# One gate group per table tile instead of two per pair of tiles, in a two-layer encoder kernel

**Profiler page.** One profiled execution on the slowest core, in us unless ns is written; L12 is line 12 of the kernel. 1 busy time (PEld: TensorE's weight loads), 2 busy tenths in 40 slices (PEclk: granted clock), 3 DMA queues, 4 the chain that ended last, 5 costly groups with the idle time before them and its releaser, 6 DMA issues.

```text
span 1871.5 us, 38820 instructions
## 1 busy us (share of the span) xinstructions
PE 1843.8 (99%) x11090; PEld 1591.0 (85%) x11090; DVE 1381.0 (74%) x3018; ACT 1170.2 (63%) x2296; POOL 754.7 (40%) x586
## 2 busy tenths in 40 slices
PE   7999999999999999999999999999999999999998
PEld 6889888888888888778888998888888888888886
DVE  6864998888887666776647559987888966666666
ACT  5754666777776555555566446667777765555554
POOL 6551998677770000010063439967777500000000
PEclk9999999999999999999999999999999999999999
DMA  6345555444445575555542545554444455555554
GB/s 217 101 134 160 180 191 191 158 154 146 148 146 180 191 243 206 185 180 186 193 143 76 169 155 188 185 188 162 146 148 145 150 187 196 195 191 191 193 195 150
DMA packets 90500, 320.04 MB, mean 171 GB/s; under 512 B 10304, under 2 KB 11072, under 8 KB 90176
## 3 DMA queue, kind: packets, MB, share of 16 engines
q1 hardware_dynamic: 90432, 319.20, 49.9%
HBM read 318.11 MB, written 1.05 MB: 171 GB/s over the span
## 4 chain that ended last, share of the span: by engine, by line
PE 93%; DVE 3%; ACT 1%; issue 1%; POOL 1%; DMA 0%; SPq 0%; POOLq 0%; DVEq 0%; ACTq 0%
PE ps L919 26%; PE ps L921 13%; PE ps L994 12%; PE ps L996 12%; PE ps L997 12%; PE ps L941 5%; PE ps L892 2%; PE ps L890 2%; PE ps L895 2%; ACT work L1146 1%; PE ps L906 1%; PE ps L605 0%; PE ps L800 0%; PE ps L744 0%; POOL tab_lo L1431 0%
## 5 line engine op out<-in xcount | busy, mean ns | idle before, releaser
L919 PE MATMUL ps<-x_hl,tab_hi 128*128 128x512 f32 x2048 | 725.9, 399 | 0.0
L1492 POOL TENSOR_TENSOR tab_lo<-raw,tab_hi 128x512 fp32r<-128x512 f32 x448 | 575.2, 1298 | 254.6 <-ACT tab_hi L1272 167.0
L921 PE MATMUL ps<-x_hl,tab_lo 128*128 128x256 f32 x2048 | 571.4, 279 | 0.0
L2071 DVE TENSOR_TENSOR tab_lo<-raw,tab_hi 128x512 fp32r<-128x512 f32 x512 | 356.1, 697 | 256.2 <-ACT tab_hi L1384 254.7
L919 PEld LDWEIGHTS ps<-x_hl,tab_hi 128*128 128x128 f32 x2048 | 384.4, 188 | 89.8 <-DVE tab_lo L1965 0.3
L1272 ACT ACTIVATE tab_hi<-raw 128x512 fp32r<-128x512 f32 x504 | 316.0, 630 | 196.5 <-PE ps L921 195.5
L994 PE MATMUL ps<-tab_lo,w_hi 128*128 128x512 f32 x1024 | 399.4, 390 | 0.7 <-DVE w_lo L2111 0.7
L996 PE MATMUL ps<-tab_hi,w_hi 128*128 128x512 f32 x1024 | 398.5, 389 | 0.0
L997 PE MATMUL ps<-tab_hi,w_lo 128*128 128x512 f32 x1024 | 398.4, 389 | 0.0
L921 PEld LDWEIGHTS ps<-x_hl,tab_lo 128*128 128x128 f32 x2048 | 386.0, 188 | 0.0
L1384 ACT ACTIVATE tab_hi<-raw 128x512 fp32r<-128x512 f32 x512 | 320.2, 625 | 92.9 <-PE ps L997 92.2
(11 more groups left out here) (226 smaller groups left out, 2327.5 us busy)
## 6 DMA issues: line engine op xcount, KB each, us to landing
raw<-tab_u SPq DMA_DIRECT2D x256, 512.0 KB, 3.2
raw<-tab_v SPq DMA_DIRECT2D x256, 512.0 KB, 3.2
raw<-w_proj SPq DMA_DIRECT2D x64, 512.0 KB, 3.6
raw<-w_proj SPq DMA_DIRECT2D x16, 384.0 KB, 3.1
work<-cdft SPq DMA_DIRECT2D x8, 256.0 KB, 5.9
work<-sub_keys SPq DMA_DIRECT2D x2, 1024.0 KB, 4.9
work<-pmat SPq DMA_DIRECT2D x4, 304.0 KB, 5.2
x<-x_in SPq DMA_DIRECT2D x2, 512.0 KB, 3.8
```

Source lines behind the costliest of these rows:

```text
L919: mm(ps[:, s, :], hi, x_hl[:, 4 * h + k, :, :].rearrange("p a t -> p (a t)"), start=(h + k == 0), stop=False, skip_group_check=True)
L921: last = mm(ps[:, s, 0:256], lo, x_hi[:, 4 * h + k, :], start=False, stop=(h + k == 4), skip_group_check=True)
L1492: tt(half(tab_lo, s, h), half(raw, s, h), half(tab_hi, s, h).bitcast(F32), ALU.subtract).then_inc(lo_pool.sem, 1)
L2071: v.tensor_tensor(half(tab_lo, s, h), half(raw, s, h), half(tab_hi, s, h).bitcast(F32), ALU.subtract).then_inc(lo_dve.sem, 1)
```

**Starting point.**

- time, median of 3 runs: 1873.75 us (1873.26 to 1875.16)
- the profiled execution: 1873.26 us, its span 1871.5 us
- busy share of the span: PE, PEld, DVE, ACT, POOL: 99%, 85%, 74%, 63%, 40%
- share of PE in the chain that ended last: 93%
- granted clock of TensorE, mean: 0.998
- 400 to 450 us (gate stage of layer 1), busy of 50 us: PE, DVE, ACT, POOL: 50.00, 44.07, 37.25, 36.12

**Computes.**

```python
def peer(x, w_query, sub_keys, u_tab, v_tab):
    ...
    idx = jnp.take_along_axis(cand_idx, pos, axis=-1)   # 128 picks for each of 256 tokens
    g = jax.nn.softmax(best, axis=-1)
    def block(args):
        xb, ib, gb = args
        ue = jnp.take(u_tab, ib, axis=0)
        a = jax.nn.gelu(jnp.einsum('thkd,td->thk', ue, xb).astype(jnp.float32), approximate=False)
        ve = jnp.take(v_tab, ib, axis=0)
        return jnp.einsum('thk,thkd->td', (gb * a).astype(ve.dtype), ve)
...
def long_conv(u, kf, bias):
    L = u.shape[1]
    uf = jnp.fft.rfft(u, n=2 * L, axis=1)
    y = jnp.fft.irfft(uf * kf[None], n=2 * L, axis=1)[:, :L]
    return y + u * bias
...
def reference(x, ...):
    for l in range(2):
        ...                                             # projections, attention, Hyena, FNet, output
        x = x + peer(rmsnorm(x, norm2_g[l]), ...)
    return rmsnorm(x, final_g)
```

**Patch.** On TensorE, a group of gates follows each u tile; it was two groups behind each second tile. VectorE takes one group in each step: the rows of the next group, then in turn a pair's sum with the odd group's columns, or the pair's gating, and then the weighing of this group. The gating of a pair comes later in that order, and the weighing behind it. ScalarE's distances and one-hot columns are moved between its other work. At the start of the stage the sum of pair 27 now comes ahead of the first group's one-hot rows, and at the end some work moves into the tail. In `hyena_multiply` all four products go to SBUF, and one `link` of two is gone.

```diff
@@ TensorE
                         u_tile(i, s, lo_pool, LO_G)
-                        if s % 2:
-                            gates(i, s - 1, first)
-                            gates(i, s, first)
+                        gates(i, s, first)
@@ ScalarE
                 def gate_quad(i):
+                    distances(i, 0, False)
+                    gelu_of_sums(i * 2 - 2, 0)
                     u_upper(i, 0)
-                    gelu_of_sums(i * 2 - 2, 0)
+                    one_hot_i(i, 0, False)
                     u_upper(i, 1)
                     keep_part(i * 2 - 1, 2)
-                    distances(i, 0, False)
-                    one_hot_i(i, 0, False)
+                    distances(i, 2, False)
+                    gelu_of_sums(i * 2 - 1, 2)
                     u_upper(i, 2)
-                    gelu_of_sums(i * 2 - 1, 2)
+                    one_hot_i(i, 2, False)
                     u_upper(i, 3)
                     keep_part(i * 2, 0)
-                    distances(i, 2, False)
-                    one_hot_i(i, 2, False)
...
                 gelu(GATE0 // 2 - 1, 2)
+                distances(GATE0 // 4, 2, True)
                 u_upper(GATE0 // 4, 2)
+                one_hot_i(GATE0 // 4, 2, True)
                 u_upper(GATE0 // 4, 3)
                 keep_part(GATE0 // 2, 0)
-                distances(GATE0 // 4, 2, True)
-                one_hot_i(GATE0 // 4, 2, True)
@@ VectorE, hyena_multiply
                     v.tensor_tensor(prod[:, 0, :, :], re, spec[:, 0:2, o, :], ALU.mult)
+                    v.tensor_tensor(prod[:, 1, :, :], im, spec[:, 2:4, o, :], ALU.mult)
+                    v.tensor_tensor(prod[:, 2, :, :], re, spec[:, 2:4, o, :], ALU.mult)
                     link(v.tensor_tensor(prod[:, 3, :, :], im, spec[:, 0:2, o, :], ALU.mult))
-                    v.tensor_tensor(im, im, spec[:, 2:4, o, :], ALU.mult)
-                    link(v.tensor_tensor(re, re, spec[:, 2:4, o, :], ALU.mult))
-                    v.tensor_tensor(y_spec[:, 0, :, :], prod[:, 0, :, :], im, ALU.subtract)
-                    v.tensor_tensor(y_spec[:, 1, :, :], re, prod[:, 3, :, :], ALU.add)\
+                    v.tensor_tensor(y_spec[:, 0, :, :], prod[:, 0, :, :], prod[:, 1, :, :], ALU.subtract)
+                    v.tensor_tensor(y_spec[:, 1, :, :], prod[:, 2, :, :], prod[:, 3, :, :], ALU.add)\
                         .then_inc(y_spec_done.sem, 1)
@@ VectorE, gate stage
                 for s in (2, 3):
                     u_lower_early(EARLY // 4 + 1, s)
+                sum_pair(GATE0 // 2 - 1, 2)
                 settled(dve)
...
-                def gate_step(i, s, following):
-                    n = i * 4 + s - GATE0
-                    if following:
-                        dve.wait_ge(*at(gates_ready, l, n + 1))
-                        hot_rows(n + 2, 0)
-                        dve.wait_ge(*at(gates_ready, l, n + 2))
-                        hot_rows(n + 3, 1)
-                        hot_columns(n + 3)
-                    sum_pair(i * 2 + s // 2, s)
-                    weigh_group(n, 4)
-                    weigh_group(n + 1, 5)
-                    gate_pair(i * 2 + s // 2, s, n + 2)
-                    dve.wait_ge(*at(gated, l, i * 2 + s // 2 + 1 - GATE0 // 2))
-
-                def gate_quad(i, last=False):
-                    gate_step(i, 0, True)
-                    if last:
-                        for s in range(2):
-                            for h in range(2):
-                                u_lower_half(i + 1, s, h)
-                    gate_step(i, 2, not last)
+                def gate_quad(i, first=False, last=False):
+                    for s in range(4):
+                        n = i * 4 + s - GATE0
+                        if not (last and s == 3):
+                            if not (first and s == 0):
+                                dve.wait_ge(*at(gates_ready, l, n))
+                            hot_rows(n + 1, (s + 1) % 2)
+                            if s == 2:
+                                sum_pair(i * 2, 0)
+                            elif s == 0 and not first:
+                                sum_pair(i * 2 - 1, 2)
+                            if s % 2 == 0:
+                                hot_columns(n + 1)
+                        if s == 1 and not first:
+                            gate_pair(i * 2 - 1, 2, n)
+                            dve.wait_ge(*at(gated, l, i * 2 - GATE0 // 2))
+                        if s == 3:
+                            gate_pair(i * 2, 0, n)
+                            dve.wait_ge(*at(gated, l, i * 2 + 1 - GATE0 // 2))
+                        if last and s == 3:
+                            u_lower_half(i + 1, 0, 0)
+                            u_lower_half(i + 1, 0, 1)
+                        weigh_group(n, 4 + s % 2)
 
                 hot_rows(0, 0)
-                hot_rows(1, 1)
-                hot_columns(1)
-                sum_pair(GATE0 // 2 - 1, 2)
                 dve.wait_ge(*at(gelu_done, l, GATE0 // 2))
                 dve.wait_ge(*at(unit_set, l, 3))
-                gate_quad(GATE0 // 4)
+                gate_quad(GATE0 // 4, first=True)
@@ VectorE, tail_quad
-                            if s >= 2 or not first:
+                            if s or not first:
                                 u_lower_half(i, s, h)
-                        if s == 3 or s == 1 and not first:
+                        if s % 2:
                             sum_pair(i * 2 + s // 2 - 1, (3 - s))
-                        elif s % 2 == 0 and not first:
+                        elif s or not first:
                             gate_pair(i * 2 + s // 2 - 2, s, GROUPS)
```

**Effect.** Change in run time: +0.81%.

The changed kernel takes 1889.03 us (median of 4 runs, 1888.13 to 1890.45) against 1874.45 us for the kernel before beside it, also 4 runs. The ratio is 1.0081, 95% interval 1.0065 to 1.0097: slower by 14.6 us. The profiled execution has a span of 1889.1 us where before had 1871.5. Of these 17.6 us some are chance: the profiled execution of before (1873.26 us) was its fastest, and that of after took 1890.94 us, above the median.

What follows compares the result with a forecast made beforehand. TensorE (PE) was taken to bound the kernel where the change acts. 1873.75 + 5.1 (borders) + 3.2 (first-block stalls) - 0.4 (spectral product) = about 1881.6 us; predicted 1881.5 us, range 1875.5 to 1885.5.

Steps and rivals of the forecast that it cites:

- The spectral product: In `hyena_multiply`, one of two links goes, about 0.1 us each of four times on PE's waited path: -0.4 us.
- The borders: In the gate stage, 64 more returns from bfloat16 to float32r products, 0.08 us each: about +5.1 us.
- The stall at the first gate block: At each layer's gate stage start, PE waits some 1.6 us for late one-hot rows: +3.2 us in all.
- No new stall in the steady gate stage: A pair's gating ends about 0.4 us before PE wants the banks; no new stall, a slip being the range's upper end.
- The reordering: In the steady gate stage, VectorE's new order removes work PE never waited for, so there is nothing to win.

**Why the prediction was wrong.**

The forecast was slower, by 7.75 us, to 1881.5 us with a range up to 1885.5; measured were 1889.03 us and 14.6 us. The direction was right, the size was not, and one step had the wrong sign.

**Main cause.** Two parts of the change cost time, and they add up: with the gate stage's change alone the kernel took 8.3 us more, with the spectral product's change alone 6.2 us more. The first was forecast (5.1 + 3.2 = 8.3 us; that it agrees to the tenth is luck, as the measured 8.3 has an interval of 5.3 to 11.6). The second was not: VectorE's last two operations of the product now read both inputs from SBUF and were held up beside GpSimd's subtractions.

**The spectral product (`hyena_multiply`): the step that failed.** It was put at -0.4 us, since one `link` of VectorE goes and PE waits for this product. It cost 6.2 us. The products went from PSUM to SBUF, so the closing subtraction and addition read both inputs from SBUF, while GpSimd subtracts in SBUF beside them. In the trace of the kernel before these two take 0.69 and 0.68 us with one input in PSUM and GpSimd at work beside them; after the change they take 1.31 to 1.75 us beside GpSimd and 0.68 us alone. PE's wait for the product rose from 2.1 to 6.8 us in four products. With GpSimd held back until the product was done, all eight took 0.69 us, and the kernel gained 4.05 of the 6.2 us. The Trainium skill, "SBUF — State Buffer", section "Who interferes with whom", says that a VectorE instruction with two SBUF inputs contends with a GpSimd instruction that reads SBUF. The Trainium skill, "SBUF — State Buffer", section "Summary: rules for kernel authors", adds that of two such instructions the one issued second waits until the first has ended. The trace agrees: the subtraction started at 87.85 us, behind the start of the last of GpSimd's four at 87.61, and ended at 89.43, 0.54 us behind that one's end at 88.89. In the second product both closing operations ended 0.54 to 0.55 us behind the end of the GpSimd subtraction that had started before them. The missing link itself did what was forecast: with GpSimd held back the wait was 1.6 us, 0.5 below the 2.1 of before. About 1.6 of the 6.2 us are more than that wait explains. A further stretch of TensorE at 1.2 GHz fits them: behind the first layer's second product the same PE work took 4.19 us instead of 2.58, and the mean granted clock was 0.996 or 0.997 in all seven runs with the new product alone, against 0.998 or more in 19 of 21 runs of the kernel before. What brings such a stretch stays open.

**Where the fault could be seen beforehand.** GpSimd's four subtractions stood in the timeline of the kernel before from 83.25 to 88.24 us, over VectorE's last two operations of the product at 87.32 and 87.92, and in the second product from 100.69 to 105.69, over the whole of both (102.60 to 103.88). The forecast priced only the missing link, and so took an operation with a new home for its inputs to last as long as the old.

**The borders: right.** Going back from the bfloat16 gate products to the float32r products of the table was put at 0.08 us, from a first product of 0.48 us against 0.40 for the others, and 64 further borders at 5.1 us. The period of two tiles went from 7.106 to 7.187 us, 0.08 more. With the borders as the only cost left of the change (the product as before, and the first rows ahead of the sum), the kernel was 4.75 us slower.

**The stall at the first gate block: right.** It was put at 1.6 us in each layer, 3.2 us in all, because the one-hot rows of the first group now stand behind a sum that waits for ScalarE. The trace shows the block at 347.96 us where it could have started at 346.38, 1.6 us. With the spectral product as before and the rows ahead of the sum again, the wait was gone and the kernel was 3.6 us faster than with the gate stage's change as it was.

**No new stall in the steady gate stage: right.** The gating, which frees two banks of PSUM, was to come some 0.4 us before PE wants them, and no wait of PE stands there after the change; how much was really left was not read. The reordering bought nothing, because PE waited for nothing there: it was busy 50.00 of 50 us before. More rounds of the same products in smaller blocks only added borders.

**What to carry to other kernels.**

When a change moves an operand between PSUM and SBUF, look in the timeline at what GpSimd does at that moment; here a 128x512 float32 operation of VectorE with both inputs in SBUF lasted up to 1.75 us beside GpSimd instead of 0.68, and one with an input in PSUM did not notice it. Moving GpSimd's work to another moment moves this cost unless nothing of the kind runs there: held back, it slowed a later operation of VectorE from 0.69 to 1.50 us. Where PE never waits, splitting work into more and smaller blocks has nothing to win and adds borders (0.08 us each here), so count them first. The first and last pass through a reordered loop deserve a forecast of their own, from the time at which each input is ready there.

**What the runs showed of the hardware.**

- VectorE's 128x512 float32 operation with both inputs in SBUF took 1.31 to 1.75 us beside GpSimd's subtractions, and 0.68 to 0.69 us without; with one input in PSUM it took 0.68 to 0.70 us beside them. GpSimd paid too in the second product of each layer: its four subtractions there took 5.88 us instead of 5.00, while those beside the first product took 4.97 us, as before.
- In the two Hyena parts the old product came with one stretch at 1.2 GHz in each record and the slow one with two. The mean granted clock of the runs goes the same way (0.996 or 0.997 in all 13 runs with the slow product, 0.998 or more in 19 of 21 of the kernel before); where each run has its stretches is known for the profiled ones only.
